# Experts' weights in eight places throughout, loops over four experts a pass, second bias in the last scatter products

### What is the reference?

```python
def moe(h, router_w, router_b, moe_w1, moe_b1, moe_w2, moe_b2):
    xt = h.reshape(-1, d)
    logits = xt @ router_w + router_b
    top_v, top_i = lax.top_k(logits, TOP_K)                    # 4 of 32
    gate = jax.nn.softmax(top_v, axis=-1)
    combine = jnp.sum(one_hot(top_i, N_EXPERTS) * gate[..., None], axis=1)
    for e in range(N_EXPERTS):                                 # 32
        hid = xt @ moe_w1[e] + moe_b1[e]                       # w1: 1024 x 2048, f32
        act = clamped_swiglu(hid[:, :D_FF], hid[:, D_FF:])
        out = out + combine[:, e:e + 1] * (act @ moe_w2[e] + moe_b2[e])   # w2: 1024 x 1024
    return out
```

### Which lines change?

All weights go through eight places in turn: the six pairs of `ring` and the two of `ahead`, over the whole stage. Since four experts make 24 transfers, the place of a transfer repeats after four experts or fewer (`PLACES` divides 24), and the loops of all engines take four experts a pass: experts 0 to 3 and 28 to 31 stand in straight code, 4 to 27 in the loop. Expert 0 adds no second bias; instead the scatter of expert 30, which runs within expert 31, takes one more product into each of its eight sums.

```diff
...
-        def place_of(e, i):
-
-            return PAIRS[i if isinstance(e, int) and e == 0 else (i - AHEAD) % len(PAIRS)]
...
+        PLACES = len(PAIRS) + AHEAD
+        GROUP = 4
+        def place_of(m, i):
+
+            return (len(PAIRS) * m + i) % PLACES
...
+        def here_count(g, m, i):
+
+            p = place_of(m, i)
+            before = BASE[PAIRS[p][0]] if p < len(PAIRS) else 0
+            return g * (16 * GROUP * len(PAIRS) // PLACES) + 16 * (before + (len(PAIRS) * m + i) // PLACES + 1)
+
+        def experts(fori, one):
+
+            for m in range(GROUP):
+                one(0, m, m)
+            with fori(1, E // GROUP - 1) as g:
+                for m in range(GROUP):
+                    one(g, m, g * GROUP + m)
+            for m in range(GROUP):
+                one(E // GROUP - 1, m, E - GROUP + m)
...
-            def output_bias(c):
-
-                if c == 0:
-                    pe.wait_ge(gates_T_made, 1)
-                    pe.wait_ge(ld_b2, 16)
-                if c >= 4:
-                    pe.wait_ge(b2_added, c - 3)
-                mm(bank[SCATTER[c % 4]][:, 0:T], b2_rows[:, P * c:P * (c + 1)], gates_T, start=True, stop=True).then_inc(b2_done, 1)
...
+            def scatter(e, c, bias):
 
                 if c == 0:
                     pe.wait_ge(hot_T_made, e + 1)
                     pe.wait_ge(ylo_made, e + 1)
+                    if bias:
+                        pe.wait_ge(gates_T_made, 1)
+                        pe.wait_ge(ld_b2, 16)
...
                 mm(out, y_hi[:, f_], hot_T[c // 4], start=True, stop=False)
+                if bias:
+                    mm(out, b2_rows[:, P * c:P * (c + 1)], gates_T, start=False, stop=False)
                 mm(out, y_lo[:, f_], hot_T[c // 4], start=False, stop=True).then_inc(scat_done, 1)
...
                     if not first and k in (1, 4):
                         for c in range(4):
-                            scatter(e - 1, 4 * (k // 4) + c)
+                            scatter(e - 1, 4 * (k // 4) + c, last_one)
                     if first and k == 1:
                         turn_gates()
-                    if first and k in (2, 4):
-                        for c in range(4):
-                            output_bias(4 * (k // 4) + c)
...
-                if first:
-                    pe.wait_ge(b2_added, KC)
...
-            for e in (0, 1):
-                extra(e, e == 0)
-                expert(e, e == 0, False)
-            with pe.Fori(2, E - 1) as e:
-                extra(e, False)
-                expert(e, False, False)
-            extra(E - 1, False)
-            expert(E - 1, False, True)
+            experts(pe.Fori, one)
...
+                    if isinstance(g, int) and g == 0 and n < PLACES:
+                        first_ready(n)
+                    else:
+                        sp.wait_ge(w_free, g * (2 * GROUP * len(PAIRS)) + 2 * (n - PLACES + 1))
...
+                    sp.dma_start(dst, src).then_inc(place_here(m, i), 16)
...
-            expert_in(0, first_ready)
-            expert_in(1, second_ready)
-            expert_in(2, third_ready)
-            with sp.Fori(3, E) as e:
-                expert_in(e, lambda i: sp.wait_ge(w_free, e * EPI - EPI + (2 * i + 2)))
+            experts(sp.Fori, expert_in)
...
-                if first:
-                    for c in range(KC):
-                        dve.wait_ge(b2_done, c + 1)
-                        own(tt(xT[:, c, :], xT[:, c, :], bank[SCATTER[c % 4]][:, 0:T], ALU.add), b2_added, wait=False)
...
+            experts(dve.Fori, one)
...
+            experts(act.Fori, one)
```

More of the change, by code:

```diff
@@ L232, in build @@
             sem(n) for n in ["scat_done", "scat_add", "ex_self", "ex_pe", "ex_dve", "ex_actv"]]
-        b1_made, which_made, hi_made, gates_made, gates_T_done, gates_T_made, b2_done = [
-            sem(n) for n in ["b1_made", "which_made", "hi_made", "gates_made", "gates_T_done", "gates_T_made", "b2_done"]]
+        b1_made, which_made, hi_made, gates_made, gates_T_done, gates_T_made = [
+            sem(n) for n in ["b1_made", "which_made", "hi_made", "gates_made", "gates_T_done", "gates_T_made"]]
         hot_made, turned, hot_T_made, gate_slot_made, pick_made, act_turned, act_T_made, ld_b1 = [
@@ L237, in build @@
                              "act_T_made", "ld_b1"]]
-        b2_added, ld_b2, yhi_evac, ylo_made, glu_done, sums_copied, low_gained = [
-            sem(n) for n in ["b2_added", "ld_b2", "yhi_evac", "ylo_made", "glu_done", "sums_copied", "low_gained"]]
+        ld_b2, yhi_evac, ylo_made, glu_done, sums_copied, low_gained = [
+            sem(n) for n in ["ld_b2", "yhi_evac", "ylo_made", "glu_done", "sums_copied", "low_gained"]]
         scores_rows, decay_in, decay_exp, xt_start = [sem(n) for n in ["scores_rows", "decay_in", "decay_exp", "xt_start"]]
@@ L476, in build @@
         K_SPLIT = 5
-        def ahead_of(e, i):
-            return isinstance(e, int) and e == 1 and i < 2 * AHEAD
+        PLACES = len(PAIRS) + AHEAD
+        GROUP = 4
+        assert (GROUP * len(PAIRS)) % PLACES == 0 and E % GROUP == 0
         def at_least(eng, s, v):
@@ L485, in at_least, with step_rows, place_here @@
                 eng.wait_ge(s, v)
-        def place_of(e, i):
-            return PAIRS[i if isinstance(e, int) and e == 0 else (i - AHEAD) % len(PAIRS)]
[L491 to L499, removed]
+        def place_of(m, i):
+            return (len(PAIRS) * m + i) % PLACES
+        def step_rows(m, i):
+            p = place_of(m, i // 2)
+            return ring[:, PAIRS[p][i % 2], :] if p < len(PAIRS) else ahead[:, 2 * (p - len(PAIRS)) + i % 2, :]
+        def place_here(m, i):
+            p = place_of(m, i)
+            return w_here[PAIRS[p][0]] if p < len(PAIRS) else ahead_here[p - len(PAIRS)]
+        def here_count(g, m, i):
+            p = place_of(m, i)
+            before = BASE[PAIRS[p][0]] if p < len(PAIRS) else 0
[8 more added lines that the diff above has]
+                one(E // GROUP - 1, m, E - GROUP + m)
         def flat3(ap):
@@ L1108, in _, with w_wait @@
             last.then_inc(counts_done, 1)
[L1109 to L1113, removed]
+            def w_wait(g, m, i):
+                if i % 2 == 0:
+                    pe.wait_ge(place_here(m, i // 2), here_count(g, m, i // 2))
             def turn_gates():
@@ L1153, in hidden_bias, with hidden @@
                 return last
-            def hidden(e, k, x, quarters=range(4)):
-                w_wait(e, k)
-                rows = ahead[:, k, :] if ahead_of(e, k) else ring[:, w_slot(e, k), :]
+            def hidden(g, m, k, x, quarters=range(4)):
+                w_wait(g, m, k)
+                rows = step_rows(m, k)
                 for q in quarters:
@@ L1168, in turn_act, with output @@
                 last.then_inc(signal, 1)
-            def output(e, i, b):
-                w_wait(e, KC + i)
+            def output(g, m, i, b):
+                w_wait(g, m, KC + i)
+                rows = step_rows(m, KC + i)
                 for f in range(2 * i, 2 * i + 2):
@@ L1176, in output @@
                         last = mm(half_of(b, n), act_T[:, f % 4, CAP * (f // 4):CAP * (f // 4 + 1)],
-                                  ring[:, w_slot(e, KC + i), o:o + 512], start=(f == 0), stop=(f == FC - 1),
+                                  rows[:, o:o + 512], start=(f == 0), stop=(f == FC - 1),
                                   skip_group_check=True)
@@ L1190, in turn_hot @@
                 last.then_inc(turned, 1)
-            def scatter(e, c):
+            def scatter(e, c, bias):
                 if c == 0:
@@ L1201, in scatter, with extra @@
                 mm(out, y_hi[:, f_], hot_T[c // 4], start=True, stop=False)
+                if bias:
+                    mm(out, b2_rows[:, P * c:P * (c + 1)], gates_T, start=False, stop=False)
                 mm(out, y_lo[:, f_], hot_T[c // 4], start=False, stop=True).then_inc(scat_done, 1)
-            def extra(e, first):
+            def extra(g, m, e, first):
                 n = load_rounds(pe, e)
@@ L1220, in extra @@
                         for k in range(KC):
-                            last = hidden(e, k, ex_xg)
+                            last = hidden(g, m, k, ex_xg)
                         last.then_inc(ex_pe, 1)
@@ L1230, in extra @@
                         for i in range(4):
-                            last = output(e, i, 7)
+                            last = output(g, m, i, 7)
                         last.then_inc(ex_pe, 1)
@@ L1240, in extra, with expert @@
                         pe.wait_ge(ex_dve, r * XD + XD)
-            def expert(e, first, last_one):
+            def expert(g, m, e, first, last_one):
                 pe.wait_ge(xg_evac, e + 1)
@@ L1247, in expert @@
                 for k in range(split):
-                    hidden(e, k, xg).then_inc(w_free, 1)
+                    hidden(g, m, k, xg).then_inc(w_free, 1)
                     if not first and k in (1, 4):
```

(59 more changed lines are left out.)

### Where does the old version spend its time?

How to read it: one execution, slowest core, us unless ns; L and a number is a source line. 1 busy time by engine, 2 the same in 40 slices (tenths; PEclk the granted TensorE clock), 3 DMA queues, 4 the chain that set the end, 5 groups by cost and what they waited for, 6 DMA issues and landing times.

```text
span 1798.2 us, 25701 instructions
## 1 busy us (share of the span) xinstructions
PE 1651.3 (92%) x9760; PEld 948.3 (53%) x9761; DVE 718.3 (40%) x1758; ACT 359.4 (20%) x993; POOL 126.8 (7%) x164
## 2 busy tenths in 40 slices
PE   7998999899989999887999998989898989999897
PEld 6666777688878577666334333333333333333333
DVE  4564787677543322423323232222323232322223
ACT  2333535545232100311011010101011010101012
POOL 2000212112222000040000000000000000000000
PEclk9998999899999899998999999999999999999999
DMA  9872764463333353585799999999999999999995
GB/s 202 158 129 45 99 97 87 74 105 97 105 119 119 111 183 119 186 308 205 281 385 429 429 428 429 428 429 428 429 428 429 428 429 428 429 428 429 428 428 236
DMA packets 102217, 501.79 MB, mean 279 GB/s; under 512 B 7601, under 2 KB 69458, under 8 KB 77408
## 3 DMA queue, kind: packets, MB, share of 16 engines
q1 hardware_dynamic: 95266, 484.23, 72.7%
q0 software_dynamic: 2704, 9.70, 1.8%
q10 hardware_dynamic: 4177, 6.92, 1.2%
HBM read 492.25 MB, written 9.43 MB: 279 GB/s over the span
## 4 chain that ended last, share of the span: by engine, by line
PE 55%; DMA 34%; DVE 6%; ACT 2%; issue 2%; ACTq 0%; POOL 0%; SPq 0%; DVEq 0%; POOLq 0%
DMA ring<-in_moe_w 34%; PE bank L599 12%; PE bank L1160 12%; PE bank L670 9%; PE bank L1176 3%; PE bank L691 3%; PE bank L835 1%; PE bank L930 1%; PE bank L892 1%; PE bank L928 1%; PE bank L568 1%; PE bank L788 1%; PE bank L918 1%; DVE SC L1656 1%; PE bank L907 1%
## 5 line engine op out<-in xcount | busy, mean ns | idle before, releaser
L1160 PE MATMUL bank<-ring,arena 128*64 128x512 f32 x2016 | 465.0, 600 | 54.1 <-DMA ring<-in_moe_w 50.7
L1160 PEld LDWEIGHTS bank<-ring,arena 128*64 128x64 f32 x2016 | 134.9, 137 | 327.7 <-issue 218.1
L1176 PE MATMUL bank<-ring,arena 128*64 128x512 f32 x1024 | 226.8, 595 | 15.9 <-ACT arena L2535 15.9
L2072 DVE TENSOR_TENSOR xT<-xT,bank 128x288 f32<-128x288 f32 x256 | 99.1, 448 | 272.0 <-PE bank L1202 264.0
L670 PE MATMUL bank<-hT,ring 128*128 128x288 f32 x640 | 172.8, 413 | 1.4 <-ACT arena L2285 1.4
L1176 PEld LDWEIGHTS bank<-ring,arena 128*64 128x64 f32 x1024 | 70.7, 137 | 146.7 <-issue 127.9
L670 PEld LDWEIGHTS bank<-hT,ring 128*128 128x128 f32 x640 | 117.5, 194 | 28.3 <-issue 2.1
L2533 ACT ACTIVATE arena<-arena 128x512 f32<-128x512 f32 x32 | 20.2, 630 | 531.7 <-DVE arena L2021 531.7
L599 PE MATMUL bank<-hT,ring 128*128 128x288 f32 x496 | 125.9, 410 | 0.0
L1656 DVE SCALAR_TENSOR_TENSOR SC<-arena,prm,SC 128x256 f32<-128x256 f32 x240 | 112.6, 532 | 1.1
L2068 DVE SCALAR_TENSOR_TENSOR arena<-bank,arena 128x512 bf16<-128x512 f32 x31 | 23.3, 751 | 215.6 <-ACT arena L2527 215.6
(11 more groups left out here) (383 smaller groups left out, 1889.2 us busy)
## 6 DMA issues: line engine op xcount, KB each, us to landing
ring<-in_moe_w SPq DMA_DIRECT2D x190, 2048.0 KB, 24.4
ring<-in_w_in SPq DMA_DIRECT2D x32, 1024.0 KB, 10.4
ring<-in_xa_kv SPq DMA_DIRECT2D x8, 1024.0 KB, 5.6
ring<-in_cache_mem_k SPq DMA_DIRECT2D x8, 1024.0 KB, 5.0
ring<-in_cache_mem_v SPq DMA_DIRECT2D x8, 1024.0 KB, 5.0
ring<-in_state_gdn POOLq DMA_DIRECT2D x8, 512.0 KB, 6.1
out_state_s<-ring POOLq DMA_DIRECT2D x8, 512.0 KB, 4.3
ring<-in_conf_pw SPq DMA_DIRECT2D x4, 1024.0 KB, 5.0
```

The source lines that it names most:

```text
L1160: last = mm(half_of(1 + q // 2, q % 2), x[:, k, :], rows[:, 512 * q:512 * (q + 1)], start=False, stop=(k == KC - 1), skip_group_check=True)
L1176: last = mm(half_of(b, n), act_T[:, f % 4, CAP * (f // 4):CAP * (f // 4 + 1)], ring[:, w_slot(e, KC + i), o:o + 512], start=(f == 0), stop ...
L2072: tt(xT[:, c, :], xT[:, c, :], bank[SCATTER[c % 4]][:, 0:T], ALU.add).then_inc(scat_add, 1)
```

### How fast was the old version?

| | us |
|---|---|
| time, median of 3 (1798.98 to 1803.41) | 1799.12 |
| the profiled execution, its own time | 1799.91 |
| its span in the profile | 1798.2 |
| PE busy | 1651.3 (92%) |
| DVE busy | 718.3 (40%) |
| ACT busy | 359.4 (20%) |
| in the chain that ended last: PE | 55% |
| in the chain that ended last: DMA (all but a little `ring<-in_moe_w`) | 34% |

### What happened to the run time?

The edit cost 5.4% of the run time.

The changed kernel takes 1898.62 us, median of 4 runs (1890.88 to 1911.64), against 1799.88 us before (median of four, one run more than in the table above): a ratio of 1.0541 (95% interval 1.0506 to 1.0577), so it is slower by 97 to 99 us. The profiled execution took 1893.99 us with a span of 1892.2 us.

A forecast was written before the change was run, and what follows sets the result against it. Weight transfers were taken to set the time, 29.4 us an expert against TensorE's 26.7. From 1799 us, minus 11 (filling up and expert 0's bias), plus 2.2 (last expert's bias), plus 3 (code) gave 1793 us, range 1784 to 1818.

The forecast's parts named there:

- weighing of new code: In the loop: four experts' code may no longer stay resident; +3 us taken, plus a possible issue gap at every expert's start.
- load on the transfers: In the loop: code packets take DMA time, 0.2 us an expert, up to 5.6 us for 28 experts; 3 us taken.
- way to slower: If issue gaps grow to 4 us in all 30 middle experts, TensorE sets the pace at 30.7 us, ending near 1840 us.
- Filling up: After expert 0: two more places hold 9.8 us of transfers against 10.8 us of DMA idle time; 10 us taken off.
- The bias: In the last expert: bias products behind its fifth weight step, the second group covered by nothing; +2.2 us.
- the about 1 us: In expert 0: without two bias groups of 2.20 us, its places come free earlier; about 1 us off.

### Why was the prediction wrong?

The forecast was 1793 us, faster; measured were 1898.62, slower by 5.4%. The main cause: the code of four experts does not stay resident, so the loop fetches code again in every pass (81 packets on the first code queue over the loop, 1 before), and TensorE waits for it. Ahead of the first products of experts 4 to 27 it stood idle for 118.6 us, 12.9 to 14.6 us at each jump back and 2.3 to 3.0 at each expert inside a pass. Behind most gaps the clock fell to the lower level (0.50 behind one of 14.55 us; 0.92 on average over the loop, against 1.00 before). TensorE took 793.7 / 24 = 33.1 us an expert, over the 29.4 us of the transfers, and set the pace. With the same loop, places and indices but without the code for extra passes, the gaps were gone and the kernel took 1792.3 us; with that code kept, six places and two experts a pass, they were gone too, at 1807.9 us.

The Trainium skill, in "Runtime: NRT & Kernel Launch", section "Instruction fetch mechanics", says that a taken branch whose target lies outside "the current 2-page window" forces a fetch of the target page "before execution can continue". The traces agree that a jump to code that is gone waits: 81 packets of code and a gap at every expert in a loop of four. They do not agree with so small a window: a loop of two showed neither in 700 us, though TensorE ran about 350 matrix products and as many weight loads in each of its passes. By the Trainium skill's 256 instructions to a block of 16 KiB (same section), that is, as an estimate, more than two pages.

Point by point:

- **The step that failed** is the weighing of new code. The prediction took code fetched anew as a load on the transfers (up to 5.6 us, of which it took 3) and, as a way to slower only, a gap of 2.69 or 1.48 us at an expert's start; at 2 us, it said, TensorE stays under the transfers. As a load the code was priced about right: the two code queues took 0.7% of the DMA engines' time over 794 us, some 5.6 us. What failed is that TensorE's wait for the code was left out of the sum. Both gaps were read where code ran for the first time, not at a jump back that has to fetch. The short gaps measured 2.6 us on average (47.2 us in 18), as read. The jump back was no term of it: 13.7 us on average in five. Together that is 115.8 us over 23 experts, 5.0 us each.
- **The clock** was no term either. Without gaps, 24 experts at 26.68 us take 640 us; with the gaps 756, and 793.7 were measured. The other 38 us go with the matrix products at the lower clock behind the gaps, where the first sixteen with w1 take up to 5.9 us instead of 3.6. The products that open an expert, those of the first bias and of w1, took 394.8 us in the 24 experts; by three experts of the kernel before that had no wait (44.8 us) it would be 358.4. These 36 us are nearly all of the 38, and the products with w2 took the same in both kernels (170.1 and 170.7 us).
- **The way to slower was the right one**: if the gap for issue grew to 4 us, TensorE would set the pace at 30.7 us an expert, 1840 us. It came out at 33.1 us and 1898.6. With the second area left unused and the loop kept, the kernel took 1896.5 us, so the eight places have no part in the loss.
- **Filling up was right.** The idle stretch of the DMA engines from 890 to 910 us is gone (share 1.00 and 1.00 instead of 0.17 and 0.75), and without the code for extra passes the kernel's transfers end near 1761 us, some 14 us before those of the kernel before, its time being lower by 0.63% (ratio 0.9937, 0.9916 to 0.9958). That this is due to the eight places alone is not shown, since code is missing as well. In the changed kernel's loop nothing waits for transfers any more, so they are worth nothing there.
- **The bias was mis-sized.** Forecast were 2.2 us at the end, from one group of four products, each 0.55 us when run in a row. Put between two bf16 products, each adds 0.8 us, and where the transfers no longer cover the last expert both groups count, 6.3 us by the trace. Moving it back to expert 0 changed the time by less than the measurement separates (1788.4 against 1792.3 us, each beside its own runs of the kernel before): the transfers then end about 4 us later. So the about 1 us that was forecast for taking it out of expert 0 was too little.
- **Code as a load on the transfers** may be the right concern in fully straight code. With no loop the kernel took 1812.3 us, with no gap over 2.9 us from expert 1 on, but with the transfers ending some 15 us later than with the loop of four whose code stays resident. That the code's packets delay them is argued, not shown.

### What carries over to other kernels?

Before a loop's body is made longer, look at the queues that carry code over the loop in the profile: if they show next to nothing (1 packet on each in 794 us here, before the change), the body is resident, and that is worth something which no row of the trace before prices. Code that is never executed counts in the body's length: here leaving out a skipped branch turned 1898.6 into 1792.3 us, and two experts a pass stayed resident where four did not. A gap read where code runs on does not price a jump back that has to fetch (here 2.6 us against 13.7 on average), and the clock lost behind the gaps is to be added (here 38 us to 116 us of gaps).

### What did the runs show of the hardware that was not expected?

- The wait for code depends on what else the DMA queues carry. With the weights at 384 GB/s on average in the loop of four the jump back took 12.9 to 14.6 us and a skip 2.3 to 3.0; with an eighth of the weights (57 GB/s) 6.1 to 7.2 and 0 to 0.4 us.
- TensorE was granted 0.50 of its clock in the stretch of the jump back, after 14.55 us of idleness. Short gaps could do it too: 0.59 over 4 us behind a gap of 2.92 us.
- With code fetched all the way in straight code, the last transfers ran at 200 to 240 GB/s for 15 us, about half of their rate, although all had been issued; with hardly any code fetched, in the loop of four without the code for extra passes, they ran at 403 to 429 GB/s until they ended.
